# Two mixtures of experts: h in halves of w1 and w3, and rows gathered two items ahead

### Which function is being tuned?

```python
def expert_step(acc, p):
    w1e, w3e, w2e, c = p
    h = jax.nn.silu(x2d @ w1e) * (x2d @ w3e)     # 1024 -> 512
    return acc + c[:, None] * (h @ w2e), None    # 512 -> 1024
...
h = layernorm(ALPHA * h + f, post_ln_g[l, 1], post_ln_b[l, 1])
```

### What was edited?

Each quarter of PSUM now takes 128 columns of w1 and 128 of w3 (`w13` reads two neighbouring bricks at once), so Silu's part and its factor lie in the same 128 partitions, the gate is over 128 columns, and one 128x128 transpose turns it. For two bricks to be neighbours the second layer's experts begin one slot later, and that slot is marked as loaded without a load. Rows are gathered two items ahead: `gather(l, g + 2)` in one piece after h, `turn_gathered(l, g + 1)` ahead of w2 in both layers, and item 1 is selected and gathered before the first item.

```diff
-        xg, hs = view(0, 256), view(256, 256)
+        xg, hs = view(0, 256), view(256, 128)
+        h_halves = ps[:, 0, 0:256].rearrange("p (w n) -> p w n", w=2)
...
-        VB, QB, OB, E1 = KB + 2, KB + 4, KB + 6, KB + 8
+        VB, QB, OB, UNUSED, E1 = KB + 2, KB + 4, KB + 6, KB + 8, KB + 9
...
                     for q in range(QUARTERS):
-                        w = (w1, w3)[q // 2]
-                        last = pe.matmul(ps[SLOTS * q:SLOTS * (q + 1), 0, 0:256], xTg[:, k, :],
-                                         w[:, k, (q % 2) * 256:(q % 2 + 1) * 256], start=(k == 0), stop=(k == NC_ - 1),
+                        last = pe.matmul(h_halves[SLOTS * q:SLOTS * (q + 1)], xTg[:, k, :],
+                                         w13[:, :, k, q * P:(q + 1) * P], start=(k == 0), stop=(k == NC_ - 1),
                                          skip_group_check=True)
                 last.then_inc(sem(f"h_ready{l}"), 1)
-                gather(l, g + 1, False, (0, 1))
+                gather(l, g + 2, False)
                 pe.wait_ge(sem(f"hs_ready{l}"), g + 1)
                 pe.sem_inc(sem("turn_begun"), 1)
-                for m in range(2):
-                    last = pe.transpose(ps[:, 4, m * 64:(m + 1) * 64], hs[64:128, m * P:(m + 1) * P], ident[64:128, 64:128])
-                last.then_inc(sem(f"h_turned{l}"), 1)
-                if l == 0:
-                    gather(l, g + 1, False, (2,))
-                else:
-                    turn_gathered(l, g + 1, False)
+                pe.transpose(ps[:, 4, 0:P], hs, ident).then_inc(sem(f"h_turned{l}"), 1)
+                turn_gathered(l, g + 1, False)
                 pe.wait_ge(sem(f"hT_ready{l}"), g + 1)
                 for k in range(4):
-                    if k == 2 and l == 0:
-                        turn_gathered(l, g + 1, False)
...
                 live_groups = pe.value_load(tab[0:1, l, LIVE_GROUPS:LIVE_GROUPS + 1], min_val=1, max_val=GROUPS_OF_TURNS)
+                gather(l, 1, False)
...
-                    act.activation(hs[64:128, :], ps[0:64, 0, 0:256], ACT.Silu).then_inc(sem(f"silu_ready{l}"), 1)
-                    act.wait_ge(sem(f"xg_ready{l}"), g + 2)
-                    act.wait_ge(sem(f"xg_turned{l}"), g + 1)
+                    act.activation(hs, h_halves[:, 0, :], ACT.Silu).then_inc(sem(f"silu_ready{l}"), 1)
+                    act.wait_ge(sem(f"xg_ready{l}"), g + 3)
+                    act.wait_ge(sem(f"xg_turned{l}"), g + 2)
                     move(xg, ps[:, 2, 0:256]).then_inc(sem(f"xg_moved{l}"), 1)
...
                 dve.tensor_copy(tab[0:1, l, ORDER:], table[0:1, ORDER:]).then_inc(sem("order_ready"), 1)
+                pick_item(l, 1, False)
                 move_gathered(l, 0, True)
...
-                    pick_item(l, g + 1, False)
+                    pick_item(l, g + 2, False)
                     dve.wait_ge(sem(f"silu_ready{l}"), g + 1)
-                    dve.tensor_tensor(hs[64:128, :], hs[64:128, :], ps[64:128, 0, 0:256], ALU.mult).then_inc(sem(f"hs_ready{l}"), 1)
+                    dve.tensor_tensor(hs, hs, h_halves[:, 1, :], ALU.mult).then_inc(sem(f"hs_ready{l}"), 1)
```

More of the change, by code:

```diff
@@ L465, in _ @@
             sp.dma_start(bias_rows, a["post_ln_b"][1, 0:1, :].broadcast_to([P, D])).then_inc(sem("in_lnrow"), 16)
+            for half in range(2):
+                sp.wait_ge(*arrived(UNUSED - RING, half))
+                sp.sem_inc(sem(f"brick{UNUSED % RING}_{half}"), 16)
             experts(1, [hold("r_made", 4)])
@@ L715, in route, with gather @@
                 last.then_inc(sem("ranks_ready"), 1)
[L717 to L724, removed]
+            def gather(l, g, first):
+                pe.wait_ge(sem(f"pick_ready{l}"), g + 1)
+                if not first:
+                    pe.wait_ge(sem(f"xg_moved{l}"), g)
+                for j in range(TILES[l]):
                     rows = min(P, TOKENS[l] - j * P)
@@ L729, in gather @@
                                          skip_group_check=True)
-                if j == TILES[l] - 1:
-                    last.then_inc(sem(f"xg_ready{l}"), 1)
+                last.then_inc(sem(f"xg_ready{l}"), 1)
             def turn_gathered(l, g, first):
@@ L741, in item @@
             def item(l, g, b, it):
-                w1 = brick(b).rearrange("p (k n) -> p k n", k=NC_)
-                w3 = brick(b + 1).rearrange("p (k n) -> p k n", k=NC_)
+                slot = b % RING
+                w13 = ring[:, slot:slot + 2, :].rearrange("p w (k n) -> p w k n", k=NC_)
                 w2 = brick(b + 2).rearrange("p (k n) -> p k n", k=4)
@@ L794, in mixture @@
                 keep_warm(2, 2 if l == 0 else 1)
-                gather(l, 0, True, range(TILES[l]))
+                gather(l, 0, True)
                 turn_gathered(l, 0, True)
@@ L1169, in mixture @@
                     act.sem_inc(sem(f"y_stored{l}_{buf}"), 16)
+                act.wait_ge(sem(f"xg_ready{l}"), 2)
+                act.wait_ge(sem(f"xg_turned{l}"), 1)
+                move(xg, ps[:, 2, 0:256]).then_inc(sem(f"xg_moved{l}"), 1)
                 def move_late_pick():
@@ L1625, in post_and_route @@
                 step(dve.tensor_tensor(wts[:, 1, 0:n], wts[:, 0, 0:n], e2[:, 0:n], ALU.mult))
-                dve.wait_ge(sem(f"pos_next{l}"), 1)
-                step(dve.tensor_scalar(begun, table[:, EXPERTS:EXPERTS + 1], -float(SLOTS), 2.0 * SLOTS, ALU.mult, ALU.add))
+                dve.wait_ge(sem(f"pos_next{l}"), 2)
+                step(dve.tensor_scalar(begun, table[:, EXPERTS:EXPERTS + 1], -float(SLOTS), 3.0 * SLOTS, ALU.mult, ALU.add))
                 step(dve.tensor_scalar(rk2, pos2, begun, None, ALU.add))
@@ L1637, in post_and_route @@
                 step(dve.tensor_scalar(bs2, rk2, 0.0, None, ALU.is_lt))
-                step(dve.scalar_tensor_tensor(rk2, pos2, float(SLOTS), bs2, ALU.add, ALU.mult))
+                step(dve.scalar_tensor_tensor(rk2, pos2, 2.0 * SLOTS, bs2, ALU.add, ALU.mult))
                 dve.tensor_copy(pos_i[:, l, :].rearrange("p (c n) -> p c n", c=2)[:, :, 0:n], rk2).then_inc(sem("pos_ready"), 1)
@@ L1668, in mixture @@
                 with dve.Fori(0, n) as g:
-                    pick_item(l, g + 1, False)
+                    pick_item(l, g + 2, False)
                     dve.wait_ge(sem(f"silu_ready{l}"), g + 1)
-                    dve.tensor_tensor(hs[64:128, :], hs[64:128, :], ps[64:128, 0, 0:256], ALU.mult).then_inc(sem(f"hs_ready{l}"), 1)
+                    dve.tensor_tensor(hs, hs, h_halves[:, 1, :], ALU.mult).then_inc(sem(f"hs_ready{l}"), 1)
                     dve.wait_ge(sem(f"h_turned{l}"), g + 1)
-                    dve.tensor_copy(hT.rearrange("p (a m) s -> p m a s", a=2),
-                                    ps[:, 4, 0:128].rearrange("p (m a s) -> p m a s", m=2, a=2)).then_inc(sem(f"hT_ready{l}"), 1)
+                    dve.tensor_copy(hT.rearrange("p k s -> p (k s)"), ps[:, 4, 0:P]).then_inc(sem(f"hT_ready{l}"), 1)
                     move_gathered(l, g + 1, False)
```

### What did one profiled run look like?

How to read it: one execution, slowest core, us unless ns; L and a number is a source line. 1 busy time by engine, 2 the same in 40 slices (tenths; PEclk the granted TensorE clock), 3 DMA queues, 4 the chain that set the end, 5 groups by cost and what they waited for, 6 DMA issues and landing times.

```text
span 753.9 us, 18759 instructions
## 1 busy us (share of the span) xinstructions
PE 687.5 (91%) x7539; PEld 422.6 (56%) x7540; DVE 304.4 (40%) x925; ACT 210.5 (28%) x546; POOL 18.2 (2%) x22
## 2 busy tenths in 40 slices
PE   6999899978998989988599999999997999998985
PEld 5888457753555555544237846856554555554541
DVE  0799842266222222222154401777348222212226
ACT  1551342052222222221042101477511222222212
POOL 0000000020000000000200000000000000000001
PEclk9999899989999999999798999999998999999999
DMA  9999330512799899999999900000109976925944
GB/s 294 360 390 387 100 138 7 203 72 59 299 352 399 291 371 379 358 358 357 327 360 387 347 1 0 2 1 1 55 2 365 396 277 217 405 103 200 406 167 166
DMA packets 87246, 176.42 MB, mean 234 GB/s; under 512 B 7824, under 2 KB 21881, under 8 KB 87209
## 3 DMA queue, kind: packets, MB, share of 16 engines
q1 hardware_dynamic: 73200, 158.41, 57.3%
q0 software_dynamic: 2528, 9.57, 3.5%
q10 hardware_dynamic: 11481, 7.94, 3.4%
HBM read 164.11 MB, written 11.80 MB: 233 GB/s over the span
## 4 chain that ended last, share of the span: by engine, by line
PE 68%; DMA 17%; DVE 6%; ACT 4%; issue 3%; ACTq 2%; POOL 1%; SPq 0%; DVEq 0%; POOLq 0%
PE ps L755 15%; DMA ring<-in_moe_w 14%; PE ps L776 8%; PE ps L546 7%; PE ps L669 4%; PE ps L909 4%; PE ps L885 4%; PE ps L976 3%; PE ps L727 3%; PE ps L641 2%; PE ps L652 2%; PE ps L738 2%; PE ps L823 2%; PE ps L579 1%; PE ps L944 1%
## 5 line engine op out<-in xcount | busy, mean ns | idle before, releaser
L755 PE MATMUL ps<-ring,work 128*32 128x256 f32 x2816 | 164.8, 386 | 20.3 <-issue 10.3
L755 PEld LDWEIGHTS ps<-ring,work 128*32 128x32 f32 x2816 | 96.3, 111 | 83.4 <-issue 33.5
L1069 ACT ACTIVATE work<-ps 128x256 f32<-128x256 f32 (+6 forms) x148 | 53.3, 374 | 227.6 <-PE ps L776 101.5
L1671 DVE TENSOR_TENSOR work<-work,ps 64x256 f32<-64x256 f32 x44 | 18.7, 424 | 197.1 <-ACT work L1188 177.4
L776 PE MATMUL ps<-ring,work 128*32 128x256 f32 x1408 | 89.9, 384 | 0.9 <-DMA ring<-in_moe_w 0.9
L1405 DVE SCALAR_TENSOR_TENSOR work<-work,wdw 128x272 f32<-128x272 f32 x150 | 65.2, 500 | 1.0
L727 PE MATMUL ps<-tok,work 128*32 128x256 f32 (+1 forms) x928 | 64.6, 385 | 0.4 <-DVE work L1655 0.4
L546 PE MATMUL ps<-xT,ring 128*128 128x272 f32 x256 | 61.9, 406 | 1.1 <-DMA ring<-in_conv_w_pw 1.1
L776 PEld LDWEIGHTS ps<-ring,work 128*32 128x32 f32 x1408 | 38.9, 109 | 36.6 <-DVE work L1673 13.0
L546 PEld LDWEIGHTS ps<-xT,ring 128*128 128x128 f32 x256 | 50.3, 197 | 12.0 <-DVE xT L1382 1.1
L1188 ACT ACTIVATE work<-ps 64x256 f32<-64x256 f32 x42 | 15.8, 376 | 94.9 <-PE ps L755 94.9
(11 more groups left out here) (273 smaller groups left out, 715.9 us busy)
## 6 DMA issues: line engine op xcount, KB each, us to landing
ring<-in_moe_w SPq DMA_DIRECT2D x120, 1024.0 KB, 12.0
ring<-in_conv_w_pw SPq DMA_DIRECT2D x12, 1024.0 KB, 12.0
ybuf<-work ACTq DMA_DIRECT2D x42, 128.0 KB
ybuf<-const POOLq DMA_DIRECT2D x2, 2560.0 KB, 10.9
ring<-in_kv_w_k SPq DMA_DIRECT2D x4, 1024.0 KB, 14.0
ring<-in_kv_w_v SPq DMA_DIRECT2D x4, 1024.0 KB, 11.5
ring<-in_attn_w_q SPq DMA_DIRECT2D x4, 1024.0 KB, 10.8
ring<-in_attn_w_o SPq DMA_DIRECT2D x4, 1024.0 KB, 10.8
```

The lines of the kernel that those rows point to most:

```text
L755: last = pe.matmul(ps[SLOTS * q:SLOTS * (q + 1), 0, 0:256], xTg[:, k, :], w[:, k, (q % 2) * 256:(q % 2 + 1) * 256], start=(k == 0), stop=( ...
L1069: return act.activation(dst, src, ACT.Copy)
```

### How long did it take before?

| | |
|---|---|
| median of 3 runs (lowest, highest) | 754.91 us (753.06, 755.57) |
| profiled execution, span | 753.9 us |
| PE, PEld, DVE, ACT busy | 687.5, 422.6, 304.4, 210.5 us |
| items | 24 in the first mixture, 20 in the second |
| start of h to the next start of h | 7.74 us (251.75 to 259.49), two items 14.33 us (595.85 to 610.18) |
| 190 to 263 us | PE busy 69.80 us, DMA share 0.90, 337 GB/s |
| 263 to 372 us | PE busy 92.67 us, DMA share 0.99, 360 GB/s |
| 600 to 660 us | PE busy 57.81 us, DMA share 0.82, granted clock 1.00 |
| 660 to 720 us | PE busy 55.98 us, DMA share 0.65, granted clock 1.00 |

### What did the forecast say?

TensorE's chain of waits was taken to bound the second mixture, and the first up to 263 us, then weight loads. Items 2 + 1.8 less, starts 1.4 more: 2.4 us less, 752.5 us, range 749.5 to 755.2.

### Did it help?

The kernel now needs 1.4% less time.

The changed kernel takes 744.87 us (median of 4 runs, 744.35 to 745.72) against 754.9 before: ratio 0.9863, 95% interval 0.9841 to 0.9885. That is 10 us less, where 2.4 were forecast. The profiled executions have spans of 743.9 and 753.9 us. Three single executions lie far above all others of their kernels and are left out of all comparisons: 2344.27 us of the changed kernel (its matmuls of 256 columns took about 1,100 ns instead of 386), 1713.14 us of the kernel with rows gathered two items ahead alone, and 1152.98 us of the kernel before.

What follows compares the result with a forecast made beforehand.

Steps and rivals of the forecast that it cites:

- the gather ends last, at 0.91. That saves 0.1: Second mixture, between h and transpose: gate done in about 0.75 us, gather at 0.91; 0.1 saved per item, 2 us over twenty.
- ends before that copy anyway: Second mixture: the turn of gathered rows no longer waits for its move, but ended before the copy behind the transposes anyway.
- From the transpose to w2: Second mixture: one 128x128 transpose takes about as long as two of 64x64, so nothing changes up to the second matmul.
- The first mixture's items: 0.15 us less per item, over 1.6 us for eleven items before the loads take over, and 0.2 behind the last load.
- +0.5, -0.12 and -0.5: First mixture, per item: gather ahead of transpose 0.5 more; wait for hT 0.87 to 0.75; w2 1.87 instead of 1.00 + 0.37 + 1.00.
- items are worth nothing where the loads lead: First mixture after 263 us: weight loads lead, DMA share 0.99; an item saved gains nothing until the last load has landed.
- The start of each mixture: One item more selected and gathered before the first item, part hidden under the sequencer's waits: 0.7 us each, 1.4 more.
- The price of the other side: Each start's selection and extra gather fully on the path, about 2.5 us each, items gain nothing: 757.5 us; slower 0.12.

Runs made afterwards that it cites:

- the halves alone: Kernel before with h in halves of w1 and w3, the narrow gate and single transpose, rows still gathered one item ahead: 754.14 us, ratio 0.9988.

### Why was the prediction wrong?

The direction was right, the size was not: 2.4 us less were forecast, within 749.5 to 755.2, and 744.87 us was measured against 754.9.

**The main cause.** In the second mixture an item, from one h stage to the next, fell from 7.165 to 6.89 us, since both chains that led from h to the w2 stage were shortened at once. One is the gate's: Silu, product, the transposes, and the copy that makes hT, the input of w2. It became shorter by fewer columns. The other is the gather, ScalarE's move of the gathered rows, and their turn, which TensorE does ahead of w2. It fell away as a bound, since rows gathered two items ahead are already moved. w2 had started 5.37 or 5.45 us after the first matmul of h, in turns, and now starts after 5.15. The stretch from the first h to the last store fell from 147.06 to 142.71 us: 4.35 of the 10. With the halves and the narrow gate alone the copy was done 0.23 us earlier, but w2 waited for the turn, the item stayed at 7.165 us and the kernel took 754.14. With rows gathered two items ahead alone the item was 7.12 us and the kernel took 751.42.

**The step that failed: between h and the transpose "the gather ends last, at 0.91. That saves 0.1".** This term of the sum was too small. Counted from the first matmul of h, the product was done at 4.31 us instead of 4.53, and the transpose started at 4.45 instead of 4.68. So all that the gate gained, 0.23 us, reached the transpose, and the gather did not hold it back: with half of the gather left out in the second mixture the transpose still started at 4.45, and the item took 6.88 us. The gather ended level with the gate, and not 0.16 us behind it.

**A second step that failed: that the turn of the gathered rows "ends before that copy anyway", the copy that makes hT.** So the prediction put the end of the turn's wait for the move at nothing, and took the gate's chain as the only one before. In every other item before, the copy was done 5.31 us after the first matmul of h, but w2 started only at 5.45, behind the turn. Taken alone, the end of this wait is worth 0.045 us per item (7.165 to 7.12). But without it the gate's 0.23 us were worth nothing, as the run with the halves alone shows. That the prediction's sum held both parts of the change, and so came out in the right direction, does not make its mechanism right.

Together that is 0.27 us per item where 0.1 was counted. The second mixture has 21 items (the product runs 21 times there and 23 times in the first mixture, not 20 and 24), so 20 lie between its first and its last h: 5.4 us. Of this 0.9 went into a wait for the last expert's w2, a load limit that the prediction did not see in this mixture. From the transpose to w2 the prediction expected no change, and where the copy released w2 there was none: 0.69 us with two transposes (594.61 to 595.30, two items ahead alone), 0.70 with one (600.65 to 601.35).

**The first mixture's items: the mechanism was right, one term was not.** It forecast 0.15 us less per item (the terms it lists, +0.5, -0.12 and -0.5, give 0.12) from an unsplit w2 and a gather ahead of the transpose; it was 0.28 (7.74 to 7.46). The term that was off is the gather: with all of it ahead of the transpose, the transpose starts 4.99 us after the first matmul of h instead of 4.68, so 0.31 later and not 0.5. From there to w2 it is 0.71 us instead of 0.80, and from w2 to the next h 1.75 instead of 2.26. The stretch from the end of the first h to the mixture's end fell by 2.6 us, where 1.8 were counted; with two items ahead alone it fell by 2.4, with the halves alone it grew by 0.3. The size is not sure: with half of the second mixture's gather left out, the same first mixture took only 1.0 less than before. That items are worth nothing where the loads lead fits: TensorE's waits for loads in that stretch were 15.0 us, and 10.1 before.

**The start of each mixture: wrong sign in the first.** It counted 0.7 us each for the extra selection and gather. From the first gather to the first h stage the changed kernel needs only 0.2 us more (5.54 against 5.35 in the first mixture, 4.28 against 4.04 in the second); in the first mixture the extra gather falls into 1.86 us in which TensorE had stood still. The stage behind it then took 3.66 us instead of 5.1, at a granted clock of 1.00 instead of 0.71. This is 1.3 us in the profiles compared. It is no safe gain: the same shortening, had by two matmuls without use in the gap, left the kernel at 755.11 us (755.26 beside it without them), and the kernel before also had a short stage in a second profile, behind 1.27 us of standing still. The price of the other side, 757.5 us, does not follow from its terms (twice 2.5 us on 754.9 is 759.9).

**What stays open.** 2.2 of the 10 us between the two profiles lie ahead of the first gather, in a program that is the same there. 1.7 of it are matmuls at 105 us that took 5.64 or 3.95 us; both were seen with the kernel before, so this comes and goes between executions. The other 0.5 is there at 95 us already (a piece of the chain begins at 95.12 us before and at 94.59 in the changed kernel), and with half of the second mixture's gather left out the same piece began at 95.44, later than before. What the items and starts of the mixtures explain (4.35 + 2.6 + 1.3 = 8.3 us, less 0.5 lost in the other two stretches) is below the lower end of the measured gain's interval (8.7 us, from 0.9885 of 754.9). What the rest is, no run shows.

**What sets the item now.** The gate and the gather are now level in the second mixture: with half of the gather left out there an item took 6.88 us, and with the wide gate and the whole gather 7.12.

### What carries over to other kernels?

When the chain of waits alternates between two paths from one item to the next, list both with their ends; the other one is the bound on what shortening the first can give, and two changes that each gain next to nothing alone can gain much together. Look for the part that can be moved out of the item (here a move that another engine made between two matmul stages) before shortening what lies beside it. In stretches that loads lead, a shorter item shows as a longer wait for loads, not as time. And compare two kernels from first matmul to first matmul of the timeline: in the chain of waits the same 64 matmuls of h read 3.45 us with a gather behind them and 3.50 without, and the 32 of w2 read 1.86 behind a turn and 1.93 behind a wait, although the timeline has 1.93 for both.

### What did the runs show of the hardware?

Silu over 128 partitions and 128 columns took 278 ns, over 64 partitions and 256 columns 376; the product 288 against 424. The elements are as many, so it is not their number that sets the time. If it goes with the columns alone, these are 0.77 and 1.06 ns for each column less, an estimate from two forms each. The Trainium skill ("ScalarE: Activation LUTs", section "What ACT_TABLE_LOAD costs") gives one element per cycle and lane, 0.833 ns, for every function; the trace is near that with 0.77. The Trainium skill ("VectorE: DVE Perf Modes", section "Why `tensor_reduce` can't reduce along partition axis") describes each partition as a lane of its own with data streaming along the free dimension, and the product's two forms agree.

A matmul that reads its 256 columns as two pieces of 128, 4096 elements apart in the ring, took the same 386 ns as one piece of 256. In two profiles (the kernel before, and the halves alone) TensorE stood still for 1.86 us ahead of the first h stage, and the stage took 5.1 us at a mean granted clock of 0.71, between TensorE's levels of 1.2 and 2.4 GHz. With the gap filled by two matmuls it took 3.64 us at 1.00, and behind 1.27 us of standing still, in the second profile of the kernel before, 3.66 at 1.00.
